# Convolution taps in the projection by single tiles, and 18 taps of one tile ahead of attention

## The diff under test

Taps are now given by a table: for each tile and part of the projection's loop, entries of first tile, number of tiles, first tap and tap after the last. Where the second tile of a pair is not yet there, the first one is worked on alone, 128 columns wide; the rest of the pair is 256 wide. Every entry covers all four channel groups, where before two groups were worked on at a time. Tile 6 gets taps 0 to 13 in the last tile's loop body and taps 14 to 17 after it; in attention, taps 0 to 17 then cover tile 7 alone, and taps 18 to 30 both tiles.

```
-            def conv_taps(pair, chs, t0, t1):
-                n0 = pair * 2 * P
+            def conv_taps(first, tiles, t0, t1):
+                n0, n = first * P, tiles * P
                 if t0 == 0:
-                    dve.wait_ge(S["glu_sb"], 2 * pair + 2)
+                    dve.wait_ge(S["glu_sb"], first + tiles)
                 for tap in range(t0, t1):
-                    for ch in chs:
+                    for ch in range(NCH):
...
-                            c.wait(back=len(chs) - 1)
+                            c.wait(back=NCH - 1)
...
-            LATE_TAP = 26
+            CONV_PARTS = {(2, 0): [(0, 2, 0, 6)], (2, 1): [(0, 2, 6, 8)], (2, 2): [(0, 2, 8, 19)],
+                          (3, 0): [(0, 2, 19, 26)], (3, 1): [(0, 2, 26, 28)], (3, 2): [(0, 2, 28, CW), (2, 1, 0, 12)],
+                          (4, 0): [(3, 1, 0, 9)], (4, 1): [(3, 1, 9, 12)], (4, 2): [(2, 2, 12, 23)],
+                          (5, 0): [(2, 2, 23, 30)], (5, 1): [(2, 2, 30, CW)], (5, 2): [(4, 1, 0, 17)],
+                          (6, 0): [(5, 1, 0, 10)], (6, 1): [(5, 1, 10, 13)], (6, 2): [(5, 1, 13, 17), (4, 2, 17, 25)],
+                          (7, 0): [(4, 2, 25, CW), (6, 1, 0, 2)], (7, 1): [], (7, 2): [(6, 1, 2, 14)]}
+            AHEAD = 18
             def conv_part(t, part):
-                j = t - 2
-                if 0 <= j < NTP - 2:
-                    if j == 0 and part == 0:
-                        dve.wait_ge(S["st_sb"], 1 + 2 * NCH)
-                    chs = (0, 1) if j % 2 == 0 else (2, 3)
-                    cuts = (0, 16, 20, CW) if t < NTP - 1 else (0, 22, 24, LATE_TAP)
-                    conv_taps(j // 2, chs, cuts[part], cuts[part + 1])
+                if (t, part) == (2, 0):
+                    dve.wait_ge(S["st_sb"], 1 + 2 * NCH)
+                for first, tiles, t0, t1 in CONV_PARTS.get((t, part), ()):
+                    conv_taps(first, tiles, t0, t1)
...
-            conv_taps(NTP // 2 - 2, (2, 3), LATE_TAP, CW)
+            conv_taps(NTP - 2, 1, 14, AHEAD)
...
             def conv_tap(tap):
-                n0 = SEQ - 2 * P
+                n0 = SEQ - P if tap < AHEAD else SEQ - 2 * P
```

More of the change, by code:

```diff
@@ L2238, in _ @@
             var_x(1)
-            def conv_taps(pair, chs, t0, t1):
-                n0 = pair * 2 * P
+            def conv_taps(first, tiles, t0, t1):
+                n0, n = first * P, tiles * P
                 if t0 == 0:
-                    dve.wait_ge(S["glu_sb"], 2 * pair + 2)
+                    dve.wait_ge(S["glu_sb"], first + tiles)
                 for tap in range(t0, t1):
-                    for ch in chs:
-                        out = cvT[:, ch, n0:n0 + 2 * P]
-                        src = glu_x[:, ch, n0 + tap:n0 + tap + 2 * P]
+                    for ch in range(NCH):
+                        out = cvT[:, ch, n0:n0 + n]
+                        src = glu_x[:, ch, n0 + tap:n0 + tap + n]
                         if tap == 0:
```

## The computation

```
q, k, v, glu = mix_project(hp, w_in[l], q_norm[l], k_norm[l])
att = sb_prompt(q, k, v, sb_bias[l])
glu_ext = jnp.pad(glu, ((0, 0), (CONV_WIDTH - 1, 0), (0, 0)))
cv = conv_module(glu_ext, conv_w[l], conv_b[l], conv_ln_g[l], conv_ln_b[l])
xp = xp + g1p * mix_merge(att, cv, w_out[l])
```

## Baseline

| what | before |
|---|---|
| median of three runs | 1175.37 us |
| profiled execution, its own time | 1175.17 us |
| its span | 1173.4 us |
| TensorE busy | 1124.7 us (96%) |
| VectorE busy | 641.4 us (55%) |
| ScalarE busy | 355.6 us (30%) |
| taps in the projection (L2253), 360 operations | 156.4 us |
| taps in attention (L2413), 120 operations | 50.3 us |

### Profiler output for the unedited kernel

The page is one execution under the profiler, slowest core; times in us unless marked ns, Lnnn a source line. Parts: engine busy times, 40 slices in busy tenths (PEclk is TensorE's granted clock), DMA queues, the critical chain, the costliest instruction groups (busy, mean ns, idle before and its releaser), DMA issues.

```text
span 1173.4 us, 19641 instructions
## 1 busy us (share of the span) xinstructions
PE 1124.7 (96%) x6700; PEld 542.7 (46%) x6700; DVE 641.4 (55%) x1271; ACT 355.6 (30%) x738; POOL 254.6 (22%) x305
## 2 busy tenths in 40 slices
PE   6899999999997989999999999999999999999996
PEld 4444444444445666666544444533333333333333
DVE  0010777877889999998985573832223223223222
ACT  2132221222128879898312222110110110110110
POOL 2011202220229910000010010123323323322322
PEclk9999999999999999999999999999999999999998
DMA  9942332133337565555523356699967697877983
GB/s 369 353 138 108 127 125 99 55 99 108 112 90 277 172 205 184 200 183 177 200 90 108 108 173 230 231 373 335 325 218 285 220 347 266 321 244 265 311 311 114
DMA packets 122630, 242.14 MB, mean 206 GB/s; under 512 B 17406, under 2 KB 31870, under 8 KB 121528
## 3 DMA queue, kind: packets, MB, share of 16 engines
q1 hardware_dynamic: 101729, 206.85, 50.2%
q0 software_dynamic: 16848, 29.66, 7.3%
q10 hardware_dynamic: 3984, 4.72, 1.2%
HBM read 371.46 MB, written 38.17 MB: 349 GB/s over the span
## 4 chain that ended last, share of the span: by engine, by line
PE 73%; DVE 9%; issue 5%; DMA 5%; ACT 5%; POOL 1%; SPq 1%; POOLq 0%; DVEq 0%; ACTq 0%
PE bank L2066 19%; PE bank L1648 19%; PE bank L2079 10%; PE bank L1847 7%; PE bank L1628 2%; PE bank L1711 2%; ACT mid L1270 1%; DVE cvT L2253 1%; PE bank L1683 1%; PE bank L2056 1%; DMA mid<-in_w_ada_dram 1%; DMA h_d<-low 1%; ACT big L1237 1%; PE bank L1766 1%; PE bank L1508 1%
## 5 line engine op out<-in xcount | busy, mean ns | idle before, releaser
L2066 PE MATMUL bank<-big,mid 128*64 128x512 f32 x1104 | 247.3, 594 | 0.0
L1648 PE MATMUL bank<-big 128*128 128x512 f32 x560 | 244.5, 594 | 0.1
L1648 PEld LDWEIGHTS bank<-big 128*128 128x128 f32 x560 | 104.8, 190 | 128.1 <-issue 128.1
L2253 DVE SCALAR_TENSOR_TENSOR cvT<-low,cw,cvT 128x256 f32<-128x256 f32 x360 | 156.4, 509 | 0.0
L2066 PEld LDWEIGHTS bank<-big,mid 128*64 128x64 f32 x1104 | 79.4, 137 | 151.3 <-issue 151.3
L2079 PE MATMUL bank<-big,mid 128*64 128x512 f32 x544 | 119.6, 592 | 0.0
L2362 DVE TENSOR_TENSOR_SCAN big<-big 128x513 f32<-128x513 f32 (+4 forms) x96 | 92.5, 1003 | 1.0 <-ACT big L1237 0.3
L1457 ACT ACTIVATE mid<-bank 128x512 f32<-128x512 f32 x17 | 10.2, 597 | 267.7 <-PE bank L2072 267.7
L915 POOL TENSOR_TENSOR st<-st,mhalf 128x16 f32<-128x16 f32 (+1 forms) x9 | 25.2, 2802 | 245.3 <-DVE st L2285 236.2
L2079 PEld LDWEIGHTS bank<-big,mid 128*64 128x64 f32 x544 | 39.1, 137 | 77.7 <-issue 77.7
L2968 DVE TENSOR_TENSOR mid<-bank,low 128x512 f32<-128x512 f32 x34 | 21.9, 685 | 95.9 <-PE bank L2079 95.9
(11 more groups left out here) (461 smaller groups left out, 1432.8 us busy)
## 6 DMA issues: line engine op xcount, KB each, us to landing
big<-in_w_gate_dram SPq DMA_DIRECT2D x74, 1024.0 KB
big<-in_w_up_dram SPq DMA_DIRECT2D x72, 1024.0 KB
big<-in_w_down_dram SPq DMA_DIRECT2D x72, 1024.0 KB
low<-in_w_ada_dram SPq DMA_DIRECT2D x32, 512.0 KB, 6.2
low<-in_cache_v_dram SPq DMA_DIRECT2D x64, 256.0 KB
big<-in_w_in_dram SPq DMA_DIRECT2D x8, 1280.0 KB, 17.3
mid<-in_w_ada_dram SPq DMA_DIRECT2D x8, 1024.0 KB, 13.5
xt<-in_x_prompt_dram SPq DMA_DIRECT2D x16, 512.0 KB, 5.9
```

The source lines that it names most:

```text
L1648: mm = pe.matmul(bank[:, 4 if cc == 2 else cc, :], hT[:, s, k, :], w_in_sb[:, k, cc * 512:(cc + 1) * 512], start=(k == 0), stop=(k == KD - 1))
L2066: mm = pe.matmul(bank[half, 2 * s + w, :], xgT[:, s, k, half], held[x][:, k, :], start=(k == 0), stop=(k == KD - 1))
L2253: c.put(V.scalar_tensor_tensor(out, src, cw[:, ch, tap:tap + 1], out, ALU.mult, ALU.add))
```

## A guess before measuring

It took VectorE as nearly full in attention, with TensorE and ScalarE holding part of each cycle: 10 us freed against a 5.5 us later start, discounted to -1 to -2.5 us, giving 1173.2 us, range 1167 to 1180.

## Timing with the edit

Change in run time: +0.4%.

The changed kernel takes 1179.94 us (median of 8 runs, 1178.74 to 1182.98) against 1175.99 us for the kernel before (8 runs). The ratio is 1.004, 95% interval 1.0026 to 1.0053: slower by some 4 to 5 us (by the interval, 3 to 6). The profiled execution of after took 1180.54 us, with a span of 1178.8 us (before 1173.4 us).

A forecast was written before the change was run, and what follows sets the result against it.

The forecast's parts named there:

- Projection: In the projection, five tiles get about 5 to 7 us more VectorE tap work each, hidden in its slack.
- Prices: VectorE's single-tile 128-column tap estimated at 0.26 to 0.28 us; 72 narrowed taps in attention free 10 us.
- The earlier query/key sum: In the projection's last tile, the query/key sum starts on time, some 1.7 us earlier than at 332.67.
- The later first scan: After the last scaling, 48 narrow taps replace 8 wide (12.7 against 5.4 us); VectorE reaches the first scan about 5.5 us later.
- The step that failed: In attention, two thirds to four fifths of the 10 us taken from VectorE count as time gained.
- The sum: Whole kernel: -10 + 5.5 = -4.5 us if VectorE alone sets attention, reduced to -1 to -2.5 us.
- The route named for a slower end: Attention held mainly by TensorE and ScalarE's round: freed 10 us become VectorE idle, 5.5 us delay stays; about 1180 us; slower 0.23.

The follow-up runs named there:

- either cut: Without taps ahead and wide taps: sample values product cut to one of eight cache pages, or ScalarE's page copies halved; five cycles 61.32 or 61.31 us, uncut 62.36.

## Looking back

### Why the prediction was wrong

The main cause of the 4 to 5 us: 64 narrow taps were put between the last scaling of the projection and the first scan of attention, where TensorE and ScalarE soon have nothing else to do (TensorE waited 3.1 and 3.3 us for VectorE there). The first scan came at 359.20 instead of 351.62 us. With those 64 taps left out and nothing else changed, it came 7.8 us earlier, counted from the start of TensorE's last product of the projection, which the taps do not move, and the end of attention 8.0 us earlier. With them put back into attention as wide taps, the whole kernel was back at the time before (1176.96 against 1175.96 us). What attention got in exchange, 8.6 us less VectorE work, shortened it by 1.6 us only, by 1.9 where it started on time.

Step by step:

- Projection: the forecast had the added tap work of five tiles hidden in VectorE's slack. It was. TensorE reached its last sample product at 344.67 us, before at 344.73, though the last GLU came 2.4 us later (316.99 against 314.61). With the single-tile schedule but no taps ahead the kernel was as fast as before (ratio 1.0006, 0.9994 to 1.0019).
- Prices: a narrow tap was put at 0.26 to 0.28 us. It measured 4.15/16 = 0.259 us in the projection and 2.18/8 = 0.27 us in attention's later cycles. Over all 68 of attention it was 20.5/68 = 0.30 us, because four of them took some 2.07 us in the early cycles, where GpSimd works too; 10 us were to be freed there, 8.6 were.
- The earlier query/key sum: forecast 1.7 us, measured 1.8 us.
- The later first scan: forecast 5.5 us, measured 7.6. The mis-sized term is the 48 narrow taps behind the scaling, 12.7 us forecast, 14.81 measured. The 8 wide taps they were set against had been slowed by GpSimd's multiply (5.37 us for 8, 0.67 us each, where 0.40 is usual), and the narrow ones were priced without it.
- The step that failed: that two thirds to four fifths of the 10 us taken from VectorE would shorten attention, as VectorE was nearly full there. Attention got shorter by 1.6 us, a fifth of the 8.6 freed. Of the eleven cycles with narrow taps only the first five follow VectorE: with the taps ahead left out, narrow taps took 1.9 us off VectorE's work up to the sixth cycle's taps, and 1.9 us off the time. Behind that nothing came back: from the sixth cycle's taps to the eleventh's it took 62.36 us with wide and with narrow taps, while VectorE's waits rose by 4.8 us to 5.3; in the changed kernel these five cycles took 62.83 us, in the kernel before 62.30. A full engine was taken for the one that sets the pace. VectorE was busy 29.75 of 30 us, but the round through TensorE and ScalarE was the longer one, by less than 2%: with the work of either cut, and wide taps, five cycles shrank by only 1.05 us, to 61.3 us, and VectorE waited no more.
- The sum: a start 5.5 us later, and attention 6.7 to 8 us shorter, were to make -1 to -2.5 us. At the end of attention it is +7.6 - 1.6 = +6.0. The route named for a slower end, cycles held by the round through TensorE and ScalarE while the later start stays, with about 1180 us, is what happened in all but the first five cycles; a slower end had been given the smallest chance.

"Perfetto Trace Analysis" of the Trainium skill, under "Identifying the Most-Contended Engine", says to improve the engine with the highest occupancy (the share of time in which it is busy) first, and that for VectorE this share is also a fair measure of how near it is to its limit. In attention that would be VectorE. Up to the sixth cycle's taps the trace agrees: with wide taps VectorE was busy 79.17 of 82.02 us, and the 1.9 us taken from it shortened this stretch by 1.9. In the next five cycles the measurement decides against it: VectorE was busy 61.07 of 62.36 us, and with 5.3 us taken from its taps they still took 62.36 us.

### What to carry to other kernels

When two engines are both nearly full in a loop, work taken from the one that sets the pace is worth only the distance to the other's bound, here 1 us in 62 for TensorE or ScalarE, and work taken from the other comes back as waits: here 5.3 us of VectorE's taps for nothing. Find out which one sets the pace, stretch by stretch, by cutting each engine's work in turn before paying for a move. Work moved ahead of a loop's first step, where the other engines wait for it, was paid in full here: 7.8 us at the first scan, 8.0 us at the end of attention. And a group's time that stands beside another engine's work is not a price: compare it with the same operation elsewhere first.

### What the runs showed of the hardware

A tap on VectorE stood still while GpSimd multiplied. GpSimd's timeline of the changed kernel (start and duration in us), and the durations of VectorE's taps from 335 to 345 us (min/median/max in ns; the records of neighbouring taps overlap, which is why they are longer than the 0.26 us from tap to tap):

```profile
336.65 2.42 POOL L923 TENSOR_TENSOR mid<-mid,qkw 128x1024 f32<-128x1024 f32 x1 [1.34 <-DVE mid L2302]
```

and the taps:

```profile
L2253 DVE SCALAR_TENSOR_TENSOR cvT<-low,cw,cvT x25: 339/341/2469, 336.5 to 344.9; 128x128 f32<-128x128 f32 x25
```

One tap, which started 0.1 us behind the multiply, lasted 2469 ns, as long as the multiply's 2.42 us; half of them took 341 ns or less. "SBUF — State Buffer" of the Trainium skill, under "SBUF: two separate sides", says that a VectorE operation with two inputs in SBUF and a GpSimd operation that reads SBUF take a shared port pair in turn, each for the whole instruction, and the other blocks. The trace agrees: 2469 ns against 2.42 us. In the kernel before, one of the 8 wide taps lasted 2597 ns beside the same multiply (2.55 us), which made the group look like 0.67 us each.

TensorE's clock fell when the first scan was late, and that cost nothing visible. Windows of the changed kernel (length, then busy us of TensorE, its weight loads, VectorE, ScalarE and GpSimd with counts; granted clock; DMA share, GB/s):

```profile
344.00:348.00 4.00, 4.00 (x51) 1.91 (x53) 4.00 (x16) 2.07 (x6) 0.00 (x0) 1.00 1.02 319
348.00:352.00 4.00, 0.86 (x13) 0.17 (x5) 3.84 (x16) 0.55 (x2) 0.00 (x0) 0.98 0.04 13
352.00:356.00 4.00, 2.69 (x7) 0.70 (x7) 4.00 (x14) 1.65 (x4) 0.00 (x0) 0.50 0.00 0
```

Having been busy 0.86 of 4 us, TensorE was granted 0.50 of its clock, 1.2 instead of 2.4 GHz, and the first four score matmuls took 2.08 us instead of 1.13. But from the first scan to the first cycle's taps the changed kernel took 12.96 us (359.20 to 372.16), and the run with the 64 taps left out, which kept the full clock from 340 to 370 us, took 12.96 us too (353.96 to 366.92). So TensorE's clock did not set the length of this stretch.
